# SiLU of the gated-delta convolution as tanh, with its banks copied out by ScalarE first

**Profile.** The page is one execution under the profiler, slowest core; times in us unless marked ns, Lnnn a source line. Parts: engine busy times, 40 slices in busy tenths (PEclk is TensorE's granted clock), DMA queues, the critical chain, the costliest instruction groups (busy, mean ns, idle before and its releaser), DMA issues. The chain is left out here.

```text
span 1652.5 us, 21369 instructions
## 1 busy us (share of the span) xinstructions
PE 1515.4 (92%) x8570; PEld 1268.9 (77%) x8570; DVE 735.9 (45%) x1454; ACT 543.3 (33%) x917; POOL 567.4 (34%) x251
## 2 busy tenths in 40 slices
PE   5989986999899999999798899879898999999995
PEld 4878975767888888888578788757688888888884
DVE  5456458574333311332344654586734233023312
ACT  5522215454232212222145312254533322122221
POOL 4363132030344344444145513220312444344440
PEclk9999997999999999999999979979999999999998
DMA  6214010000223333332242321100002332333322
GB/s 160 80 54 119 26 52 26 1 1 1 77 77 102 96 96 102 102 92 80 70 94 71 83 64 36 43 26 1 1 16 62 102 103 86 106 96 85 100 89 102
DMA packets 184516, 114.87 MB, mean 70 GB/s; under 512 B 46177, under 2 KB 172129, under 8 KB 184417
## 3 DMA queue, kind: packets, MB, share of 16 engines
q1 hardware_dynamic: 184416, 113.48, 23.9%
HBM read 110.58 MB, written 2.88 MB: 69 GB/s over the span
## 5 line engine op out<-in xcount | busy, mean ns | idle before, releaser
L1077 POOL TENSOR_TENSOR w_lo<-w_raw,w_hi 128x2048 fp32r<-128x2048 f32 (+1 forms) x100 | 453.3, 4533 | 704.9 <-ACT w_hi L847 704.9
L847 ACT ACTIVATE w_hi<-w_raw 128x2048 fp32r<-128x2048 f32 (+1 forms) x100 | 188.8, 1888 | 595.7 <-PE ps L444 595.7
L444 PE MATMUL ps<-hT_hi,w_lo 128*128 128x512 f32 x928 | 231.9, 392 | 0.0
L444 PE MATMUL ps<-hT_hi,w_hi 128*128 128x512 f32 x896 | 225.0, 393 | 0.0
L444 PE MATMUL ps<-hT_lo,w_hi 128*128 128x512 f32 x896 | 223.2, 391 | 0.0
L444 PEld LDWEIGHTS ps<-hT_hi,w_lo 128*128 128x128 f32 x928 | 175.4, 190 | 36.3
L444 PEld LDWEIGHTS ps<-hT_lo,w_hi 128*128 128x128 f32 x896 | 168.5, 189 | 35.3 <-issue 0.3
L444 PEld LDWEIGHTS ps<-hT_hi,w_hi 128*128 128x128 f32 x896 | 168.0, 189 | 34.7 <-issue 0.3
L856 ACT ACTIVATE arena<-ps 128x512 f32<-128x512 f32 (+5 forms) x256 | 118.2, 472 | 164.4 <-PE ps L555 86.5
L1594 DVE TENSOR_TENSOR ffn_tmp<-ps,ffn_tmp 128x512 f32<-128x512 f32 x44 | 30.4, 692 | 296.4 <-ACT ffn_tmp L1058 296.4
L1540 DVE TENSOR_TENSOR aT_lo<-ffn_tmp,aT_hi 128x512 fp32r<-128x512 f32 x44 | 143.7, 3266 | 30.8 <-ACT aT_hi L856 30.8
(11 more groups left out here) (262 smaller groups left out, 1844.9 us busy)
## 6 DMA issues: line engine op xcount, KB each, us to landing
w_raw<-in_w_gate_up SPq DMA_DIRECT2D x88, 512.0 KB, 4.9
w_raw<-in_w_in SPq DMA_DIRECT2D x22, 1024.0 KB, 5.5
w_raw<-in_w_down SPq DMA_DIRECT2D x16, 1024.0 KB, 5.1
w_raw<-in_w_out SPq DMA_DIRECT2D x8, 1024.0 KB, 5.1
w_raw<-in_w_down SPq DMA_DIRECT2D x8, 768.0 KB, 4.5
w_raw<-in_w_in SPq DMA_DIRECT2D x2, 1120.0 KB, 5.5
w_raw<-in_w_in SPq DMA_DIRECT2D x2, 1056.0 KB, 7.5
x_tok<-in_x SPq DMA_DIRECT2D x4, 512.0 KB, 5.2
```

The costliest lines, as they stand in the source:

```text
L444: mm = nc.tensor.matmul(out_ap, a(ab, k), b(bb, k), start=first and i == 0, stop=last and i == len(kts) - 1)
L847: nc.scalar.activation(whi[:, c % 2, 0:kt * w], raw[:, c % 2, 0:kt * w], ACT.Copy).then_inc(S["w_hi"], 1)
L1077: nc.gpsimd.tensor_tensor(wlo[:, c % 2, 0:kt * w], raw[:, c % 2, 0:kt * w], whi[:, c % 2, 0:kt * w].bitcast(F32), ALU.subtract).then_inc(S ...
```

**Old kernel.**

- measured, median of 3: 1661.11 us (1654.76 to 1662.11)
- the profiled execution: 1654.76 us, its span 1652.5 us
- TensorE busy (PE): 1515.4 us, 92%
- VectorE busy (DVE): 735.9 us, 45%
- ScalarE busy (ACT): 543.3 us, 33%
- GpSimd busy (POOL): 567.4 us, 34%
- chain of work that ended last: PE 40%; DVE 6%; issue 2%; ACT 1%
- mean granted TensorE clock: 0.961 of full speed

**Task.**

```python
def reference(x, ..., w_in, gdn_conv_w, ...):
    for l in range(DEPTH):                       # DEPTH = 2
        h = rms_norm(x, attn_norm[l])
        proj = h @ w_in[l]
        (gq, gk, gv, gz, gb, ga, nq, kcmp, vcmp, kslc, vslc, kwin, vwin, ngate,
         cb, cc, cx) = jnp.split(proj, split_at, axis=-1)
        qkv = jax.nn.silu(causal_depthwise_conv(jnp.concatenate([gq, gk, gv], axis=-1), gdn_conv_w[l]))
        hq, hk, hv = jnp.split(qkv, 3, axis=-1)
        g = -jnp.exp(gdn_a_log[l]) * jax.nn.softplus(ga + gdn_dt_bias[l])
        beta = jax.nn.sigmoid(gb)
        o_gdn = gated_delta_rule(heads(hq), heads(hk), heads(hv), g, beta)   # l2-norms of q and k inside
        o_gdn = rms_norm(o_gdn, gdn_norm[l]) * jax.nn.silu(heads(gz))
        o_nsa = nsa_attention(nq, ...)
        o_conv = cb * causal_depthwise_conv(cc * cx, conv_w[l])
        x = x + jnp.concatenate([o_gdn, o_nsa, o_conv], axis=-1) @ w_out[l]
        h2 = rms_norm(x, ffn_norm[l])
        gate, up = jnp.split(h2 @ w_gate_up[l], 2, axis=-1)
        x = x + (jax.nn.silu(gate) * up) @ w_down[l]
    return x
```

**Patch.** For groups 0 to 5 ScalarE now copies the PSUM bank into `gpre`, which is what frees the bank. VectorE convolves from `gpre` into `gcm`, with weights that one instruction at the start of each layer has halved. ScalarE computes tanh of the result back into `gpre`, and VectorE forms (tanh + 1) times the halved convolution in place in `gcm`; as silu(u) = 0.5 u (1 + tanh(0.5 u)), this is the same function. TensorE transposes from `gcm`. The counts of the semaphores follow.

```diff
-    GROUPS = [(c, g, "dve" if CHUNKS[c][0] in ("gq", "gk", "gv", "cx", "cb") else "act")
+    GROUPS = [(c, g, "dve" if CHUNKS[c][0] in ("cx", "cb") else "act")
...
# TensorE, gdn_transpose(j)
-                            mm = nc.tensor.transpose(ps[:, 3 + j % 3, t * P:(t + 1) * P], gpre[:, j % 2, t * P:(t + 1) * P], ident[:])
+                            mm = nc.tensor.transpose(ps[:, 3 + j % 3, t * P:(t + 1) * P], gcm[:, j % 2, t * P:(t + 1) * P], ident[:])
...
# ScalarE, empty_group(n)
+                        elif name in ("gq", "gk", "gv"):
+                            j = n
+                            if j >= 2:
+                                act.wait_ge(S["conv"], j - 1)
+                            i = ev(gpre[:, j % 2, 0:T], b[:, :])
...
# ScalarE, n <= 5
                             act.wait_ge(S["cy"], j + 1)
-                            if j >= 2:
-                                act.wait_ge(S["gtr"], j - 1)
-                            nc.scalar.activation(gpre[:, j % 2, 0:T], gcm[:, j % 2, :], ACT.Silu).then_inc(S["conv"], 1)
+                            nc.scalar.activation(gpre[:, j % 2, 0:T], gcm[:, j % 2, :], ACT.Tanh).then_inc(S["th"], 1)
...
# VectorE
                     def conv(j):
-                        dve.wait_ge(S["mm"], j + 1)
+                        dve.wait_ge(S["ev_act"], j + 1)
                         if j >= 2:
-                            dve.wait_ge(S["conv"], j - 1)
-                        y, v = gcm[:, j % 2, :], ps[:, j % IN_BANKS, :]
+                            dve.wait_ge(S["gtr"], j - 1)
+                        y, v = gcm[:, j % 2, :], gpre[:, j % 2, :]
                         chain(V.tensor_scalar(y, v[:, 0:T], cw[:, j, 3:4], None, ALU.mult))
                         for d in range(1, 4):
                             ins = V.scalar_tensor_tensor(out=y[:, d:T], in0=v[:, 0:T - d], scalar=cw[:, j, 3 - d:4 - d],
...
                         ins.then_inc(S["cy"], 1)
-                        dve.wait_ge(S["cy"], j + 1)
-                        dve.nop().then_inc(S["ev_dve"], 1)
+                        dve.wait_ge(S["th"], j + 1)
+                        V.scalar_tensor_tensor(out=y, in0=v[:, 0:T], scalar=1.0, in1=y, op0=ALU.add, op1=ALU.mult
+                                               ).then_inc(S["conv"], 1)
...
                     dve.wait_ge(S["params"], 16 * N_PARAMS)
+                    chain(V.tensor_scalar(cw[:], cw[:], 0.5, None, ALU.mult))
```

More of the change, by code:

```diff
@@ L476, in cmp_first @@
                     def cmp_first():
-                        pe.wait_ge(S["ev_act"], 14)
+                        pe.wait_ge(S["ev_act"], 20)
                         pe.wait_ge(S["w1"], 32)
@@ L634, in _ @@
                     pe.wait_ge(S["hop_dve"], 6 * NT)
-                    pe.wait_ge(S["ev_dve"], 10)
+                    pe.wait_ge(S["ev_dve"], 4)
                     for j in range(4):
@@ L879, in empty_group @@
                         elif name == "cc":
-                            act.wait_ge(S["gtr"], 6)
+                            act.wait_ge(S["conv"], 6)
                             i = ev(ccb[:, g, :], b[:, :])
@@ L972, in _ @@
                             act.wait_ge(S["kred"], 2)
-                            act.wait_ge(S["ev_act"], n - 5)
+                            act.wait_ge(S["ev_act"], n + 1)
                             if t >= 2:
@@ L976, in _ @@
                             nc.scalar.activation(jq[:, t % 2, :], nq[:, t, :], ACT.Square).then_inc(S["qsq"], 1)
-                    act.wait_ge(S["ev_dve"], 10)
+                    act.wait_ge(S["ev_dve"], 4)
                     for j in range(4):
@@ L1256, in gates @@
                         row4 = lambda v: v[:].rearrange("p (o h) -> p o h", o=1).broadcast_to([P, NT, GH])
-                        dve.wait_ge(S["ev_act"], 4)
+                        dve.wait_ge(S["ev_act"], 10)
                         chain(V.tensor_tensor(th4(y), gbuf[:, :, GH:2 * GH], row4(dtb), ALU.add))
@@ L1448, in _ @@
                         if name == "cx":
-                            dve.wait_ge(S["ev_dve"], g + 7)
+                            dve.wait_ge(S["ev_dve"], g + 1)
                             short_conv(g)
```

**Effect.** New time over old: 1.014, so slower.

The changed kernel took 1682.03 us (median of 4; 1677.52 to 1689.7) against 1657.93 us of the kernel before (median of 4: the three times of the table ahead and one more). The ratio is 1.014, with a 95% interval from 1.012 to 1.016: 24 us slower. The profiled execution of the changed kernel is its slowest, the one of 1689.7 us. Lines of the changed kernel stand about 17 to 22 lower in the file (L1196 became L1216, L929 became L949, L510 became L527).

The account below looks back on a forecast made before the run. TensorE bounds the convolution groups; lateness first counts at the gates' cumulative sum. Per layer 2.6 - 1.25 - 1.28, about +0.1, twice +0.2, no visible change: 1661.5 us, 8 times in 10 between 1654 and 1668.

Parts of the forecast that it names:

- The convolution stage has no gap on TensorE: Six convolution groups: TensorE works without a gap while VectorE and ScalarE wait, so later bank release or convolution costs nothing.
- The sixth group (group 5): Worst group, its copy behind the weight split in ScalarE's queue: tanh ends near 64.1, SiLU ended at 61.52, 2.6 later.
- four taps at 3.1: VectorE's convolution in the sixth group: four taps at a third of 2.31 each take 3.1 us.
- the 64.1 of the sum: Sixth group, layer 1: split end at 59.73, plus copy 0.63, taps 3.1 and tanh 0.63, puts tanh's end near 64.1.
- The table load of 1.28: Between the gates' tanh and exp, on the way to the cumulative sum: should vanish, taking 1.28 us off per layer.
- The strongest way to end slower: Table load stays, each layer waits 1.35 longer, matmuls stay longer at lower clock: some 3 us per layer; slower has 0.09.

**Why the prediction was wrong.**

The changed kernel took 1682.03 us, 24 us or 1.4% more than before, where no visible change was forecast, 1661.5 us within 1654 to 1668. The main cause is one instruction. The copy to SBUF makes the convolution's first tap read and write SBUF alone, and in three of six groups per layer it then sits out a weight split of GpSimd, the subtraction of 4.5 to 4.7 us that makes the low parts of the next weights: it took 4.38 to 4.59 us there, against 0.48 where GpSimd is idle and 0.75 before. With those three splits cut to 64 columns and all else as changed, the kernel took 1661.93 us, a ratio to before of 0.9988 (0.9963 to 1.0013). The same cut in the kernel before left its convolution stage as long as it was, though its time came out 0.7% lower (a ratio of 0.9933, 0.9907 to 0.9959); a remainder of some 0.5% outside the stage stays open.

- *The convolution stage has no gap on TensorE, and a later convolution costs nothing by itself.* It held while the lateness stayed within the slack: with the splits cut short the transposes did not wait for the convolution. It failed once taps of 4.4 us came: TensorE's transposes of the convolved tiles waited 0.54, 2.56, 0.96 and 6.62 us in layer 1, 21.0 us over both layers.
- *The sixth group (group 5): split, copy 0.63, four taps at 3.1, tanh 0.63, so tanh ends 2.6 later than SiLU did.* The step that failed is the four taps. They were priced by rows that read PSUM, and taken to cost the same from SBUF. Three of them did (2.32), but the first was held for 4.38, so the four took 6.7, and the held taps of groups 1 and 3 had by then delayed the whole list: tanh ended at 75.42, where SiLU ended at 61.52 before. With the splits cut short, and so no tap held, tanh ended at 63.57, near the 64.1 of the sum, and the stage from the start of group 1's matmuls to the start of group 18's took 88.93 us in each layer, no longer than the 89.53 and 91.01 before.
- *The table load of 1.28 between the gates' tanh and exp vanishes.* Right. In the changed kernel exp follows tanh at once and TensorE's wait for the gates' sum fell from 3.03 to 1.6 in each layer. With SiLU kept and only the copy made, the load stood there again and the wait stayed at 3.0.
- *The strongest way to end slower: that table load stays and the clock drops behind a longer wait, near 1670.* Not what happened; the load went. The drop of the clock did come, behind the new waits: eight matmuls took 2.11 us behind the wait of 6.62, against 1.22 ahead of it, with a granted clock of 0.79 over the 18 us there.

The rest of the account: the extra multiply, the tanh and their hop cost nothing that can be measured. With these alone and the taps left on PSUM the kernel took 1664.01 us, a ratio of 0.999 (0.9958 to 1.0022). The copy alone, with SiLU kept, took 1688.73 us, 1.014 (1.0115 to 1.0165): the whole loss. In layer 1 the stage from group 1 to group 18 grew by 12.07 us: 10.68 of waits for the convolution, less 1.40 at the gates' sum, and the remaining 2.8 are mostly slower matmuls behind the waits.

The trace of the kernel before already had the row that would have told it. The subtraction on VectorE that makes the low parts of activations runs there in three forms, two of which are listed here with shortest, median and longest time in ns:

```profile
L1540 DVE TENSOR_TENSOR aT_lo<-ffn_tmp,aT_hi x44: 1895/3328/3364, 471.6 to 1578.3; 128x512 fp32r<-128x512 f32 x44
L1540 DVE TENSOR_TENSOR aT_lo<-ps,aT_hi x12: 682/691/692, 307.0 to 1218.3; 128x512 fp32r<-128x512 f32 x12
```

The same subtraction of the same shape takes 691 with one operand in PSUM and 3328 with both in SBUF. The two differ in their neighbours too: those with both in SBUF ran in the feed-forward part, where GpSimd splits weights, and the others where it ran no split. Rows of one feed-forward step, from the same trace, hold the neighbour fixed:

```profile
1298.44 4.61 POOL L1077 TENSOR_TENSOR w_lo<-w_raw,w_hi 128x2048 fp32r<-128x2048 f32 x1 [6.28 <-ACT w_hi L847]
...
1298.88 0.69 DVE L1594 TENSOR_TENSOR ffn_tmp<-ps,ffn_tmp 128x512 f32<-128x512 f32 x1 [6.16 <-ACT ffn_tmp L1058]
...
1300.27 3.33 DVE L1540 TENSOR_TENSOR aT_lo<-ffn_tmp,aT_hi 128x512 fp32r<-128x512 f32 x1 [0.70 <-ACT aT_hi L856]
```

Beside one and the same split, the multiply that reads PSUM and SBUF took 0.69, and the subtraction that reads SBUF alone took 3.33 and ended at 1303.60, 0.55 behind the split's end at 1303.05. The costliest groups of the profile show its mean of 3266 as well.

The Trainium skill, on the page "SBUF — State Buffer", section "SBUF: two separate sides", says that VectorE and GpSimd share one pair of SBUF ports as an exclusive lock: of a GpSimd instruction and a VectorE instruction that uses both ports or (against one of GpSimd that reads SBUF) has two SBUF inputs, the one that starts first keeps the pair for its whole length and the other waits. The traces agree: in group 5 of layer 1 the tap that started 0.44 behind a split of 4.54 ended 0.28 behind that split's end, and with the taps back on PSUM the new multiply, which has two SBUF inputs, was held in the same way, 2.62 to 3.27 against 0.69. The page "VectorE: DVE Perf Modes" of the Trainium skill, section "Why PSUM operands drop a tier", says that a PSUM operand rules out the mode that uses both SBUF read ports. That agrees too: undisturbed the tap took 0.48 from SBUF against 0.75 from PSUM, and the faster form was the one that could be held.

**What to carry to other kernels.**

Before an operand of VectorE is moved from PSUM to SBUF, look at what GpSimd does at that moment: here the faster form of an instruction (0.48 instead of 0.75) became a 4.4 us one, because the work that released it also released a GpSimd instruction 0.4 us earlier. Price an instruction by rows with the same operand places and the same neighbours, and look for one line in two forms whose times differ by a factor. An instruction whose length ends with another engine's instruction is held, not slow.

**What the runs showed of the hardware that was not expected.**

- In the changed kernel the hold fell on the first tap alone: 4.45, 4.58 and 4.38 us in groups 1, 3 and 5 of layer 1. The three taps behind it, 511 to 509 columns wide, stayed at 0.75 each, as GpSimd ran nothing more for 9.87 us or longer.
- With SiLU gone from this stage four table loads per layer became two there: tanh and exp ran with no load between them or ahead of them, and only the two around the logarithm stayed, 1.28 us each.
